# One transformer block on 8 cores: the down product in one bank of PSUM, and the norms' parameters spread by TensorE instead of transferred

## The edit

Three edits go together.

1. **One bank for the down product.** The sum is opened as one piece of 512 columns in bank 2 (`open_down`), seeded by one ACT copy, and each slab is added by 4 matmuls of 512 columns (`down`) instead of 8 of 256. The second norm takes one `bn_stats` of 512 columns, after the last matmul. The last slab's transfer is cut in two halves of 4 KB a partition with a semaphore each; the matmuls of the first half need only the first.
2. **No transfer of own rows.** ACT copies them out of the two context slabs (`own_rows`), ahead of the splitting that overwrites these slabs.
3. **No transfer of spread parameters.** The host gives 8 rows of 512, twice, at rows 0 to 7 and 32 to 39 of a `[40, 512]` array (80 KB). ACT issues its transfer, between its copies of the `y` units, into rows of the tensor `gone`, whose content is no longer needed. ACT rounds it to the matmul's type into `row_parts`, DVE replaces rows 32 to 39 by what the rounding lost, and makes a matrix `row_of` of ones that picks a row. PE spreads each parameter row pair over 128 partitions by one matmul of 512 columns (`spread_rows`), three of them in the first norm's gap in place of 5 of the 7 `keep_warm` matmuls, one after the turning of the first two blocks. ACT copies the four results from PSUM to `norms` (`rows_out`). The turned blocks 2 and 3 go to banks 7 and 4 again, so they wait for ACT to have read blocks 0 and 1, and stand now after the first `ffn` slab.

The core of the diff:

```diff
-SUM_BANK = ((5, 1), (5, 6))
+SUM_BANK = (5, 1)
+DOWN_BANK = 2
-X1T_BANK = (7, 4, 2, 3)
+X1T_BANK = (7, 4, 7, 4)
...
+                if n == NS - 1:
+                    sp.dma_start(raw(n)[:, 0:size // 2], slabs[name][row][:, 0:size // 2]).then_inc(slab_loaded[slot_of(n)], 16)
+                    sp.dma_start(raw(n)[:, size // 2:size], slabs[name][row][:, size // 2:size]).then_inc(end_loaded, 16)
...
-            sp.wait_ge(idx_done, PAIRS)
-            sp.dma_start(x1[:], x_own).then_inc(res_loaded, 16)
...
-            sp.wait_ge(unit_done, OF_KIND["y"][1] + 1)
-            sp.dma_start(norms[:].rearrange("p n c -> p (n c)"), params).then_inc(par_loaded, 16)
...
+            def spread_rows(which):
+
+                pe.wait_ge(rows_ready, 2)
+                for n in which:
+                    if n == 3:
+                        pe.wait_ge(ln_norm, len(NORM_PIECES))
+                    one = row_of[:, 2 * n:2 * n + 2, :].rearrange("p r t -> p (r t)")
+                    for bank, c, a, b in ROWS_HOME[n]:
+                        last = mm(ps[:, bank, c:c + b - a], one, row_parts[:, a:b], start=True, stop=True)
+                    last.then_inc(rows_spread, 1)
...
+            def down(q):
+
+                n = DOWN0 + q
+                wait_slab(pe, n)
+                for kk in range(2):
+                    if q == NDOWN - 1 and kk == 1:
+                        pe.wait_ge(end_loaded, 16)
+                    for half in range(2):
+                        a = (2 * kk + half) * 512
+                        last = mm(ps[OWN * half:OWN * (half + 1), DOWN_BANK, :], hT[:, 2 * q + kk, :], raw(n)[:, a:a + 512],
+                                  start=False, stop=q == NDOWN - 1 and kk == 1)
+                last.then_inc(slab_used, 1)
...
-            keep_warm(7)
-
-            for k in range(4):
-                pe.wait_ge(ln_norm, min(k, 2) + 1)
-                turn(ps[:, X1T_BANK[k], 0:P], x1n[:, k * P:(k + 1) * P], ident[:]).then_inc(x1T_ps, 1)
+            keep_warm(2)
+            spread_rows((0, 1, 2))
+            open_down()
...
+            turn_x1((0, 1))
+            spread_rows((3,))
...
+                    if c == 0 and i == 1:
+                        turn_x1((2, 3))
...
-                if c == 0:
-                    open_sums(1)
...
+            def own_rows(half):
+
+                n = SLABS.index(("x", "y", half, 256))
+                wait_slab(act, n)
+                cp(x1[OWN * half:OWN * (half + 1), :], raw(n)[OWN:P, (TILES - 1) * 512:TILES * 512])
+
+            def rows_out(n):
+
+                act.wait_ge(rows_spread, n + 1)
+                for bank, c, a, b in ROWS_HOME[n]:
+                    last = cp(norms[:, n, a:b], ps[:, bank, c:c + b - a])
+                return last
...
+            own_rows(0)
             split_hi(5)
+            own_rows(1)
...
             load_table(ACT.Sqrt)
+            act.dma_start(rows_in, params).then_inc(par_loaded, 16)
...
+            act.wait_ge(par_loaded, 16)
+            cp(row_parts[:], rows_in).then_inc(rows_hi, 1)
             spread_stats(0)
             root(0)
+            rows_out(2)
...
             load_table(ACT.Silu)
+            for n in (0, 1, 3):
+                last = rows_out(n)
+            last.then_inc(par_ready, 1)
```

More of the change, by code:

```diff
@@ L194, in array_of, with build @@
     return name(n), sum(1 for m in range(n) if name(m) == name(n))
-def build(nc, first, x_own, absent, columns, params, slabs, out):
+def build(nc, first, absent, columns, params, slabs, out):
     with ExitStack() as ctx:
@@ L433, in _ @@
             sp.dma_start(small_t[:], columns).then_inc(small_loaded, 16)
-            own_rows, parameters = ([n for n, f in enumerate(FREED[:NS]) if f[1] == e] for e in (DECAYED, VALUE0 + 1))
             for n in range(OWN_SLABS[KT // 2]):
@@ L692, in weighted_values, with open_sums, open_down, sums @@
                 last.then_inc(pv_done, 1)
[L694 to L707 removed]
+            def open_sums():
+                pe.wait_ge(ident_r_ready, 1)
+                pe.wait_ge(masked, PAIRS)
+                pe.wait_ge(unit_out, OF_KIND["y"][2] + 1)
+                for bank in SUM_BANK:
+                    mm(ps[:, bank, 0:256].rearrange("p (a b) -> p a b", b=P), ident_r[:],
+                       ident_r[:].unsqueeze(1).broadcast_to([P, 2, P]), start=True, stop=False).then_inc(sums_open, 1)
+            def open_down():
+                mm(ps[:, DOWN_BANK, :].rearrange("p (a b) -> p a b", b=P), ident_r[:],
+                   ident_r[:].unsqueeze(1).broadcast_to([P, 4, P]), start=True, stop=False).then_inc(sums_open, 1)
+            def down(q):
[9 more added lines that the diff above has]
+                last.then_inc(slab_used, 1)
+            def sums(n, rows, end):
                 wait_slab(pe, n)
@@ L795, in _ @@
                 pe.wait_ge(hT_out, 8 * ((2 * q + 1) // 4 + 1))
-                sums(1, DOWN0 + q, [hT[:, f, :] for f in (2 * q, 2 * q + 1)], q == NDOWN - 1)
+                down(q)
         @block.scalar
@@ L868, in seed @@
             def seed():
-                act.wait_ge(sums_open, 4)
+                act.wait_ge(sums_open, 3)
                 act.wait_ge(x1_step, 2)
-                for part in range(2):
-                    last = cp(ps[:, SUM_BANK[1][part], 0:256], x1[:, 256 * part:256 * (part + 1)], ALPHA)
+                last = cp(ps[:, DOWN_BANK, :], x1[:], ALPHA)
                 last.then_inc(seeded, 1)
@@ L1203, in moments_of @@
             def moments_of(s):
-                for half in range(2):
-                    if half:
+                n = 1 if s else 2
+                for half in range(n):
+                    if s or half:
                         wait_used(dve, (OUT0 + KT // 2, NS)[s] - 1)
                     else:
-                        dve.wait_ge(sum_half, s + 1)
-                    V.bn_stats(out=stats[:, s, half, :], in_=ps[:, SUM_BANK[s][half], 0:256]).then_inc(stats_done, 1)
-                dve.wait_ge(stats_done, 2 * s + 2)
-                V.tensor_copy(stats[OWN:P, s, 2:4, :], stats[0:OWN, s, 0:2, :]).then_inc(stats_spread, 1)
+                        dve.wait_ge(sum_half, 1)
+                    part = ps[:, DOWN_BANK, :] if s else ps[:, SUM_BANK[half], 0:256]
+                    V.bn_stats(out=stats[:, s, half, :], in_=part).then_inc(stats_done, 1)
+                dve.wait_ge(stats_done, 2 + s)
+                V.tensor_copy(stats[OWN:P, s, n:2 * n, :], stats[0:OWN, s, 0:n, :]).then_inc(stats_spread, 1)
                 dve.wait_ge(stats_spread, 2 * s + 2)
-                V.bn_aggr(out=moments[:, s, :], in_=stats[:, s, :, :]).then_inc(ln_step, 1)
+                V.bn_aggr(out=moments[:, s, :], in_=stats[:, s, 0:2 * n, :]).then_inc(ln_step, 1)
             def scale_of(s):
@@ L1383 @@
     out = nc.dram_tensor("out_y", (P, 512), F32, kind="ExternalOutput").ap()
-    build(nc, *(given[f"in_{k}"] for k in ("first", "x_own", "absent", "columns", "params")),
+    build(nc, *(given[f"in_{k}"] for k in ("first", "absent", "columns", "params")),
           {k[5:]: v for k, v in given.items() if k.startswith("in_w_")}, out)
```

77 lines of the change are left out of this document (40 added, 37 removed).

## The computation

```python
proj = x @ w_in[l]
dq, dk, dv, iq, ik, iw, hq, hf, hi, hg = jnp.split(proj, pts, axis=-1)
a = _dsa_attention(...)      # index scores pick 128 keys per token, softmax over them
o = _hgrn2(...)              # gated linear recurrence, chunks of 64 tokens
...
mix = jnp.concatenate([a, r.astype(x.dtype)], axis=-1) @ w_out[l]
x = _layer_norm(ALPHA * x + mix, ln1_g[l], ln1_b[l])
ff = (jax.nn.silu(x @ w_gate[l]) * (x @ w_up[l])) @ w_down[l]
x = _layer_norm(ALPHA * x + ff, ln2_g[l], ln2_b[l])
```

## Baseline

| | us |
|---|---|
| median of 3 runs | 201.09 (200.74 to 202.14) |
| the profiled execution, its own time | 203.61 |
| its span, slowest core (core 2) | 201.6 |
| spans of the 8 cores | 197.4 to 201.6 |
| granted TensorE clock, mean by core | 0.994 to 1.000 |
| PE busy | 185.5 (92%) |
| DVE busy | 117.9 (59%) |
| ACT busy | 67.2 (33%) |
| DMA: bytes of core 2, mean rate | 61.97 MB, 307 GB/s |

### Profiler output for the unedited kernel

The page is one execution under the profiler, slowest core; times in us unless marked ns, Lnnn a source line. Parts: engine busy times, 40 slices in busy tenths (PEclk is TensorE's granted clock), DMA queues, the critical chain, the costliest instruction groups (busy, mean ns, idle before and its releaser), DMA issues.

```text
span 201.6 us, 3122 instructions; the slowest of 8 cores (197.4 to 201.6 us)
## 1 busy us (share of the span) xinstructions
PE 185.5 (92%) x1238; PEld 124.6 (62%) x1238; DVE 117.9 (59%) x262; ACT 67.2 (33%) x109; POOL 45.5 (23%) x72
## 2 busy tenths in 40 slices
PE   6899999999999999999999999999999999775670
PEld 6688886278636888858899986533333346443350
DVE  3667701599979999999989941606236528000015
ACT  2327443755376750153395320501200113000001
POOL 7400799205205999000000000005000000000000
PEclk9999999999999999999999999999999999999998
DMA  6999999999999999999999999999999999999401
GB/s 143 281 315 276 341 332 338 276 349 322 346 345 328 333 340 338 332 347 329 342 311 348 325 328 350 332 333 340 346 340 341 335 340 350 324 350 320 164 16 52
DMA packets 9453, 61.97 MB, mean 307 GB/s; under 512 B 1184, under 2 KB 1440, under 8 KB 2272
## 3 DMA queue, kind: packets, MB, share of 16 engines
q1 hardware_dynamic: 9296, 61.66, 92.1%
q10 hardware_dynamic: 144, 0.13, 0.2%
HBM read 61.52 MB, written 0.26 MB: 307 GB/s over the span
## 4 chain that ended last, share of the span: by engine, by line
PE 60%; DMA 30%; SPq 4%; DVE 3%; ACT 1%; issue 1%; DVEq 0%
PE ps L561 19%; DMA more<-in_w_down 16%; DMA ring<-in_w_in 14%; PE ps L460 10%; PE ps L461 9%; PE ps L462 9%; PE ps L714 4%; PE ps L650 2%; SPq L432 2%; SPq L427 2%; DVE ring_lo L1017 1%; ACT w_hi L801 1%; PE ps L589 1%; PE ps L690 1%; PE ps L616 1%; PE ps L635 1%
## 5 line engine op out<-in xcount | busy, mean ns | idle before, releaser
L561 PE MATMUL ps<-ring,x1T 128*64 128x512 f32 (+1 forms) x120 | 23.4, 536 | 0.0
L1210 DVE BATCH_NORM_STATS2 stats<-ps 128x6 f32<-128x256 f32 x4 | 1.7, 432 | 29.2 <-PE ps L714 29.2
L561 PEld LDWEIGHTS ps<-ring,x1T 128*64 128x64 f32 x120 | 8.5, 137 | 13.7 <-issue 12.4
L561 PE MATMUL ps<-more,x1T 128*64 128x512 f32 x72 | 16.5, 594 | 0.0
L714 PE MATMUL ps<-more,hT 128*64 128x256 f32 x96 | 11.7, 384 | 5.2 <-DMA more<-in_w_down 5.2
L1237 DVE TENSOR_TENSOR h_n<-ps,silu_n 64x512 f32<-64x512 f32 (+1 forms) x6 | 3.9, 650 | 21.2 <-ACT silu_n L992 21.2
L1017 DVE TENSOR_TENSOR ring_lo<-ring,w_hi 128x2048 fp32r<-128x2048 f32 x6 | 13.7, 2284 | 3.1 <-ACT w_hi L801 3.0
L1244 DVE STREAM_TRANSPOSE hT<-h_n 32x128 f32<-32x128 f32 (+1 forms) x48 | 14.0, 293 | 1.5
L992 ACT ACTIVATE silu_n<-ps 64x512 f32<-64x512 f32 (+1 forms) x6 | 3.3, 553 | 33.1 <-PE ps L561 33.1
L1347 POOL TENSOR_TENSOR x<-x1n,norms 128x512 f32<-128x512 f32 x1 | 1.3, 1272 | 57.4 <-DMA norms<-in_params 57.4
L561 PE MATMUL ps<-ring,xo 128*64 128x512 f32 x64 | 14.2, 595 | 0.0
(11 more groups left out here) (188 smaller groups left out, 391.2 us busy)
## 6 DMA issues: line engine op xcount, KB each, us to landing
ring<-in_w_in SPq DMA_DIRECT2D x14, 1024.0 KB, 31.9
ring<-in_w_ffn SPq DMA_DIRECT2D x13, 1024.0 KB, 24.4
more<-in_w_ffn SPq DMA_DIRECT2D x9, 1024.0 KB, 19.6
more<-in_w_down SPq DMA_DIRECT2D x6, 1024.0 KB, 33.8
ring<-in_w_down SPq DMA_DIRECT2D x5, 1024.0 KB, 33.3
ring<-in_w_out SPq DMA_DIRECT2D x4, 1024.0 KB, 27.4
first_raw<-in_first SPq DMA_DIRECT2D x4, 512.0 KB, 7.5
first_raw<-in_first SPq DMA_DIRECT2D x2, 1024.0 KB, 13.1
```

The source lines that it names most:

```text
L561: last = mm(ps[OWN * half:OWN * (half + 1), o_bank, 0:cols], stationary, raw(n)[:, (2 * kk + half) * cols:(2 * kk + half + 1) * cols], sta ...
```

## Measured

Faster: a run takes 2.6% less time than it did.

The median of four runs of the changed kernel is 196.16 us (195.97 to 196.37), and of the kernel before 201.09 (200.74 to 202.14). The ratio is 0.974, with an interval from 0.970 to 0.979: 4.9 us faster, where 4.1 were predicted. The same pair on two other chips gave 0.977 [0.972, 0.982] (198.52 against 203.18) and 0.977 [0.973, 0.982] (199.03 against 203.59). So the gain is 4.6 to 4.9 us, larger than predicted by 0.5 to 0.8. The forecast of 4.1 lies just outside the first interval and inside the two others.

A forecast was written before the change was run, and what follows sets the result against it. The DMA queue, full to its end, was taken to bound the kernel: -3.9 us for transfers removed, +0.3 for one added, -0.5 for the last slab, together -4.1, so 197.0 against the median of 201.09; range 195.9 to 198.6.

The forecast's parts named there:

- The queue bound: The full DMA queue sets the end; two transfers taken out give 3.9 us, 80 KB put in costs 0.3.
- The last slab: From last landing to end of the second norm's statistics: 1.9 us in place of 2.42, a gain of 0.5.
- Last landing near 190.7, PE still waiting before each late slab: Signs expected in the profile after; the forecast falls if PE no longer waits for the last slabs.
- one engine lagging by some 6 us: At the queue's end the last slab waits for the slowest of 16 DMA engines, at 25 GB/s.
- PE's gap: First norm's gap: spreads and opening done 0.6 us before the first turn; net for PE -0.4 to +0.3 us.
- The clock at 1.00 from 126 to 190: Sign expected in the profile after: TensorE's clock stays full from the first norm's gap to the late slabs.
- Rival D: Thinner gap drops PE to 1.2 GHz for x us, losing x/2; slower than before from 18 us; with C 0.07.
- PE's room: PE's slack before the last `down` landing, 5 us, taken to cover the gap's cost and 10 us of slow clock.
- A: Cutting the last slab costs time: the second half pays 1.8 us for its own completion, total 198.8; chance 0.11.
- B: Bytes were hidden: the last landing follows from its issue, only the last slab's 0.5 us gained, 200.6; chance 0.06.
- C: Parameters land late for the first norm; slower than before if after 133.5, 203 us at 136; with Rival D 0.07.
- near 110: Parameters' landing time on ACT's queue if each engine serves its queues in turn, after an issue near 107.7.

The follow-up runs named there:

- e3_params_moved: Changed kernel with the 1 MB parameter transfer back, no spreads by PE, seven keep-warm matmuls in the gap: 198.53 and 199.42 us, ratio 0.990 to the kernel before.
- e5_warm3: Changed kernel with three more keep-warm matmuls (six records) in the gap, behind the opening of the down sum: 198.16 us, ratio 0.976 to the kernel before.
- e9_warm_quarters: Changed kernel with three more keep-warm matmuls in the gap and the last slab's second half cut in two: 198.81 us, ratio 0.978 to the kernel before.
- e1_whole_last: Changed kernel with its last `down` slab transferred whole again: 197.50 us, ratio 0.982 to the kernel before.

## Looking back

### Why the prediction was right, and where a step of it was not

**The queue bound: right.** Bytes taken out of a full queue came back almost one for one. In time, the parameters are worth 2.4 to 2.8 (forecast 2.8), the first edit 0.8 to 1.2 (0.5, which the stretch at the end shows as 0.51), and the own rows 1.3 to 1.6 undone, or 0.5 to 0.6 by their bytes alone (0.8). With the bytes alone the parts make 3.7 to 4.6, with the own rows undone 4.5 to 5.6, against 4.6 to 4.9 measured for the whole; the forecast of 4.1 is 0.5 to 0.8 short of it. By the last engine's landings, the bytes of the two transfers are worth 3.7, where the prediction took 3.6.

**The last slab: right in size, by another way.** The prediction had 1.9 us from PE's start on the last landing to the end of the statistics. Counted from the last half's event it was 187.58 to 189.57, 1.99, against 194.32 to 196.88, 2.56, for the whole slab before; the 512-column `bn_stats` took 0.70. But on the slowest cores the last half doesn't set the end. The tenth slab's landing does, and behind it PE runs 3.65 without a stop.

**Last landing near 190.7, PE still waiting before each late slab: missed.** It was 187.6, and on four cores no wait of PE is listed, which the prediction had named as a sign against itself. In the two later executions PE waits before late slabs on every core, so the queue does bound the kernel; but the eleventh slab is no longer waited for on the slowest cores. The step that failed is the use of one execution's end as a base. The profiled execution of before lay 2.5 us over its median, perhaps because it ran on another chip, and core 2 had its latest landing, 194.32 against a mean of 192.5. The prediction read there one engine lagging by some 6 us and left that lag in place; after, in the window from 187 to 188 of core 0, nothing is left of that:

```profile
187.00:188.00 1.00, 1.00 (x8) 0.41 (x6) 0.00 (x0) 0.00 (x0) 0.00 (x0) 1.00 0.01 4
```

The prediction was saved by giving the time against the median as well. Had it also tried the other cores of the same trace, whose spans were 197.4 to 201.6, it would have seen how far the end scatters. One of its sums doesn't come out either: from 196.5 and 198.4, with 0.7% between the runs, 195.9 to 198.6 does not follow; half of that spread on each side gives 195.8 to 199.1. The measured 196.16 lies in both.

**PE's gap: order and waits right, clock wrong.** "The clock at 1.00 from 126 to 190" failed on 5 of 8 cores here, and on 1 to 4 in each of the eight other profiled executions that have the gap of four keep-warm records; with the old gap (`e3_params_moved`, both of the kernel before) or the three added keep-warm matmuls (`e5_warm3`, `e9_warm_quarters`) it is on none. The prediction judged the gap by its idle time, 0.6 us forecast, and set it beside stops of 1.91 us between slabs that had left the clock at 1.00. The rows show a gap with even less idle time, in which the clock falls all the same: PE is listed as busy from 125.05 on but for 0.1 and 0.2 us, with four of its matmuls on 40 rows (`40*128` in the rows). So idle time alone was the wrong measure of the risk. Rival D's mechanism came true for 3.4 us, and cost 1.60 to 1.65, about half of its length as the rival had it. That it cost no time that `e5_warm3` could measure is due to PE's room. The Trainium skill, "TensorE: Matmul & The Clock Gate", "What's actually happening", has activity release a throttle that is the default. The fall here and its absence with six more records agree with that reading.

**Rivals.** A (a completion of its own costs up to 1.8) falls with the halves' landings 1.26 apart and with the 4.48 us of `e1_whole_last`. The Trainium skill, "DMA: Bandwidth & Descriptors", "Rules for kernel authors", has transfers of 1 MB and more for full bandwidth; its row against two transfers is for halves of the partitions, while this cut is by columns. The fixed cost of about 2 us that the prediction took from the Trainium skill, same page, is fitted there on transfers issued by GpSimd, and these are issued by SP. At the end of this full queue the cut gained 0.8 us by the rows. B (bytes hidden) falls with `e3_params_moved`. C (parameters late) falls with the landing at 110.0. That this is the "near 110" of the prediction is luck: the issue came 4.9 us earlier than forecast, and the way from issue to landing took 7.2 us where the forecast left about 2. With an issue at 107.7 and 7.2 us the data would still have come in time, at 115, for ACT's use at 117.9.

**What stays open.** Where the 0.5 to 0.8 us beyond the forecast come from is not shown by an edit; the last engine's landing on the third chip moved some 0.6 us more than the first's, the cut allowed for. Why the engines end so far apart at all isn't settled; laying the arrays out in the old way did not change it (2.9 us).

### What to carry to other kernels

When a queue is full from end to end and its end sets the time, bytes taken out ahead of the end are time won there, and data that is a repetition of a few rows can be spread by TensorE in a gap instead. Count PE's room before rebuilding such a gap, and read the granted clock behind it on every core afterwards: a gap without idle time is not enough, and each fall eats room unseen, as does the gain itself. At the end of the queue try cutting the last transfer once, so that PE's work on the first part hides under the second; then count from the transfer before it whether PE itself has become the bound, since from there on a finer cut is worth nothing. And take the base of a forecast from more than one core and one execution.

### What was not expected of the hardware

TensorE's granted clock fell to 0.50 for 3.4 us behind a gap in which it was listed as busy but for 0.3 us. The gap held four keep-warm records of 128 columns, three spreads on 40 rows and the opening, two turns and a fourth spread; the fall came on 1 to 5 of 8 cores, by the same program and in the same place. Six more records of 128 columns, 0.83 us, kept it at 1.00 on all 16 cores of two executions.

The 16 DMA engines finish one slab far apart: between 140 and 180 us the first and the last engine's part land 3.3 to 5.5 us apart, mean of the cores, over all profiled executions. The last slab of the kernel before had its last part 4.2 to 5.3 us after the first engine had delivered its own. And a small transfer on ACT's queue, 80 KB beside SP's full queue, landed 7.2 us after its issue, half of what the slabs took.
